# Chunks of 64 in place of blocks of 128 in the gated linear attention of a hybrid encoder layer

## The chip, the cores and the metric

One Trainium2 chip, one of its cores. The metric is the device time of one execution in microseconds (us). The kernel before has three runs; one of them was profiled.

## The reference, cut to what matters

One layer over 512 tokens of width 1024 in float32: RMSNorm, a token mixer (windowed attention beside a bidirectional gated linear attention, GLA), a projection, then a mixture of 32 experts, two for each token, and a final RMSNorm. The change touches the GLA alone. It has 4 heads, keys of 64 and values of 128; in each direction every earlier token's value counts by q times k times the decays between them:

```python
cum = jnp.cumsum(ac, axis=2)          # log decays within a chunk of 64
q_dec = qc * jnp.exp(cum)
k_inv = kc * jnp.exp(-cum)
k_end = kc * jnp.exp(cum_last - cum)
scores = jnp.einsum('bnthd,bnshd->bnhts', q_dec, k_inv)
o_intra = jnp.einsum('bnhts,bnshv->bnthv', jnp.where(tri, scores, 0.0), vc)
upd = jnp.einsum('bnshd,bnshv->bnhdv', k_end, vc)
decay = jnp.exp(cum_last[:, :, 0])
def step(state, inp):
    d, u = inp
    return d[..., None] * state + u, state
o_inter = jnp.einsum('bnthd,bnhdv->bnthv', q_dec, s_prev)
```

The backward direction does the same on the flipped sequence with decays of its own and without the token itself. The sum of both is normed, multiplied by a gate and goes on to the output projection.

## The kernel before, in words

There are NT = 4 blocks of P = 128 tokens. The five engines run programs of their own that meet in semaphores. The work around the GLA is in an order written out by hand, `PLAN`: each entry is a name and an index, and every engine walks through the whole list and does its share of an entry, in the list's order. The entries ("F", u), called F0, F1 and so on here, are units of the gate and branch products (float32r matmuls at L663, three for each product; a unit has 24 of them in a gate, 48 in a branch, with 512 columns each). They lie between the GLA's entries:

```
("scores", 2), ("turn", 3), ("upd", 0), ("F", 9), ("scores", 3), ("upd", 1), ("upd", 2), ("upd", 3),
("state", 0), ("state", 1), ("F", 10), ("out", 0), ("out", 1), ("F", 11), ("ty", 0), ("ty", 1), ("out", 2), ("out", 3), ("F", 12)
```

The GLA's steps for a block b, with both directions side by side (forward on partitions 0 to 63, backward on 64 to 127):

- `cum` (TensorE, L831): four matmuls with triangular constants give the summed log decays; ScalarE's `ecums` (L1219 to L1221) takes exponentials into `e12` and `kend`; VectorE's `decayed` (L1510) and POOL (L571) multiply q and k into them. In the kernel before the decays are measured from the middle of the block, so that a block has one set of scores.
- `turn` (L656): transposes, copied by ScalarE's `qk_evac` (L1225, L1230) into `qdT` and `kiT`.
- `scores` (L853): for each head and, within it, each direction one matmul with 64 rows. VectorE's `masked` (L1520) copies what the masks let through into `S_all`.
- `updates` (L866): for each of 4 heads one matmul of 128 rows and 128 columns, which gives what the block adds to the states, into PSUM bank 2 or 3 in turn. From the third block on it waits for `u_out`. VectorE's `u_evac` (L1536) takes it out of PSUM with the decay multiplied in.
- `state_forward` (L1546) and `state_backward` (L1554), VectorE: the recurrence over the states `st`, four instructions of 64x128 a step, each step behind the one before (`link` waits for it). `between` (L1527) is the decay from the middle of a block to that of the next. The last backward step sets `st_done`, for which `outputs(0)` waits.
- `outputs` (L882, L884): for each head one matmul of `S_all` with the values and one of `qdT` with the state, added up in PSUM. ScalarE takes squares (L1241), POOL the inverse root (L535, L538), VectorE's `normed_gla` (L1575) the product, and `turn_y` (L656) transposes it.

`split_high2` on ScalarE (L1165) and `split_low2` on VectorE (L1475) split the weights of unit u + 2 in the entry of unit u. SyncE loads the weights of the units up to 17; once `yt_done`, `yt_in` and `o_sq` have reached 4 and `br_done` 8 it goes on with the later ones and the expert weights (L446); the last of these wait for `wo_done`, `hn_done` and `g_done`, which TensorE and VectorE set. POOL clears the edge states (L563) after `pv_done` and `tokp_done`. In the attention loop ahead of all this, `logits` (L732 with the full array, L733 with 64 rows) and `values` (L754, whose outputs have 64 partitions) have shapes that the prediction compares with.

## Time and profile before

| | us |
|---|---|
| median of 3 runs | 687.36 |
| the three runs | 692.27, 685.57, 687.36 |
| the profiled execution, its own time | 692.27 |
| its span in the profile | 690.1 |

The profile is of one execution; times in it count from the span's start. A matmul's start is recorded, its end modelled, and a record lasts longer than the distance to the next one, so distances between starts are what counts. Each fp32 matmul is two records: four matmuls are "x8". PE is TensorE, PEld its weight loads, DVE VectorE, ACT ScalarE; L853 is line 853 of the kernel. PEclk is the share of TensorE's full clock that was granted; the tenths of the page are 9 for 90% and more.

### The profile page before, as it was taken

The numbers are of one execution on the slowest core, as the hardware profiler recorded it, in microseconds if no ns is written. First come the engines' busy times: TensorE is split into PE (matmuls) and PEld (weight loads), VectorE is DVE, ScalarE is ACT, GpSimd is POOL, SyncE is SP. The second block draws the span as 40 slices with busy tenths as digits, with TensorE's granted clock in tenths as the row PEclk, the third lists the DMA queues.
The fourth block names the chain that finished last, engine by engine and source line by source line (L and its number), as shares of the span: only waits on it lengthen the run. The fifth ranks groups of instructions, "written<-read, shape, count | busy, mean of one in ns | idle before, by whom it ended". The sixth has DMA issues, their size and how long they took to land.

```text
span 690.1 us, 8708 instructions
## 1 busy us (share of the span) xinstructions
PE 583.5 (85%) x3334; PEld 431.2 (62%) x3335; DVE 252.6 (37%) x538; ACT 208.5 (30%) x402; POOL 95.1 (14%) x125
## 2 busy tenths in 40 slices
PE   3999999998999999999999946999999887777700
PEld 3779877777578877888888843555555444444300
DVE  4554647335333466434452771211211211111034
ACT  3454436345395632422331411110110100000013
POOL 3000404000001101100000212112112111100017
PEclk9999999999978999999999965999999999999965
DMA  7474110202213121268785382999999999999453
GB/s 227 109 242 149 51 50 5 58 0 62 61 31 89 45 57 56 62 216 301 275 354 195 150 338 66 400 420 420 418 419 419 418 420 420 421 420 418 168 231 151
DMA packets 57006, 152.01 MB, mean 220 GB/s; under 512 B 8184, under 2 KB 38160, under 8 KB 44304
## 3 DMA queue, kind: packets, MB, share of 16 engines
q1 hardware_dynamic: 51840, 141.53, 54.2%
q0 software_dynamic: 5008, 9.99, 4.0%
q8 instruction: 19, 0.31, 0.2%
q14 instruction: 11, 0.09, 0.0%
q10 hardware_dynamic: 128, 0.09, 0.0%
HBM read 147.37 MB, written 12.60 MB: 232 GB/s over the span
## 4 chain that ended last, share of the span: by engine, by line
PE 61%; DMA 21%; DVE 8%; SPq 4%; POOL 2%; issue 2%; ACT 1%; POOLq 0%; DVEq 0%; ACTq 0%
PE bank L663 35%; DMA slots<-expert_w_up 13%; PE bank L1004 9%; PE bank L656 4%; DMA slot2b<-expert_w_up 4%; PE bank L1024 4%; SPq L446 2%; DMA w<-w_in 2%; PE bank L754 1%; PE bank L831 1%; POOL zt L647 1%; SPq L399 1%; PE bank L733 1%; DVE den L1464 1%; DMA x_in<-x 1%
## 5 line engine op out<-in xcount | busy, mean ns | idle before, releaser
L1004 PE MATMUL bank<-slots,xgT 128*64 128x256 f32 x704 | 83.4, 395 | 12.1 <-DMA slots<-expert_w_gate 6.0
L1004 PEld LDWEIGHTS bank<-slots,xgT 128*64 128x64 f32 x704 | 53.2, 142 | 45.6 <-issue 13.7
L1475 DVE TENSOR_TENSOR w_low<-w,w_high 128x1024 fp32r<-128x1024 f32 x32 | 39.2, 1226 | 84.3 <-ACT w_high L1165 84.3
L663 PE MATMUL bank<-x_high,w_high 128*128 128x512 f32 x168 | 68.0, 405 | 1.0 <-DVE x_low L1406 1.0
L663 PE MATMUL bank<-x_low,w_high 128*128 128x512 f32 x168 | 66.5, 396 | 0.0
L663 PE MATMUL bank<-x_high,w_low 128*128 128x512 f32 x168 | 66.5, 396 | 0.0
L1758 DVE TENSOR_TENSOR h_sb<-h_silu,bank 128x256 f32<-128x256 f32 x16 | 6.8, 422 | 130.4 <-ACT h_silu L1308 130.4
L1308 ACT ACTIVATE h_silu<-bank 128x256 f32<-128x256 f32 x16 | 6.1, 384 | 150.6 <-PE bank L1004 150.6
L1165 ACT ACTIVATE w_high<-w 128x1024 fp32r<-128x1024 f32 x32 | 33.8, 1055 | 53.6 <-PE bank L663 53.6
L1024 PE MATMUL bank<-slots,hT 128*64 128x512 f32 x176 | 40.2, 598 | 11.2 <-DVE hT L1762 9.3
L663 PE MATMUL bank<-w_high,x_high 128*128 128x420 f32 x128 | 46.6, 364 | 1.5 <-DVE w_low L1397 1.5
L663 PE MATMUL bank<-w_high,x_low 128*128 128x420 f32 x128 | 45.2, 353 | 0.0
L663 PE MATMUL bank<-w_low,x_high 128*128 128x420 f32 x128 | 45.1, 353 | 0.0
L663 PEld LDWEIGHTS bank<-x_high,w_high 128*128 128x128 f32 x168 | 32.2, 192 | 10.1 <-issue 2.1
L663 PEld LDWEIGHTS bank<-x_high,w_low 128*128 128x128 f32 x168 | 32.2, 191 | 7.1
L663 PEld LDWEIGHTS bank<-x_low,w_high 128*128 128x128 f32 x168 | 32.3, 192 | 6.5
L1768 DVE COPY y<-bank 128x512 f32<-128x512 f32 x16 | 11.1, 692 | 65.2 <-PE bank L1024 65.2
L1455 DVE CUSTOM_DVE_ANT_0 s_sb<-bank,bias,sink 128x256 f32<-128x256 f32 (+1 forms) x32 | 17.5, 547 | 46.8 <-PE bank L733 46.7
L1024 PEld LDWEIGHTS bank<-slots,hT 128*64 128x64 f32 x176 | 12.7, 136 | 31.2 <-issue 20.1
L663 PEld LDWEIGHTS bank<-w_high,x_high 128*128 128x128 f32 x128 | 24.0, 188 | 4.2 <-DVE w_low L1397 1.8
L1314 ACT ACTIVATE y<-bank 128x512 f32<-128x512 f32 x16 | 9.6, 597 | 52.2 <-PE bank L1024 52.2
L1091 ACT ACTIVATE w_high<-w 128x512 fp32r<-128x512 f32 (+1 forms) x18 | 18.8, 1068 | 21.0 <-DMA w<-w_in 20.9
(230 smaller groups left out, 1075.5 us busy)
## 6 DMA issues: line engine op xcount, KB each, us to landing
slots<-expert_w_gate SPq DMA_DIRECT2D x22, 1024.0 KB, 22.4
slots<-expert_w_up SPq DMA_DIRECT2D x22, 1024.0 KB
slots<-expert_w_down SPq DMA_DIRECT2D x22, 1024.0 KB, 23.3
slot2a<-expert_w_gate SPq DMA_DIRECT2D x10, 1024.0 KB
slot2b<-expert_w_up SPq DMA_DIRECT2D x10, 1024.0 KB
w<-w_in SPq DMA_DIRECT2D x16, 512.0 KB, 3.9
w<-w_in SPq DMA_DIRECT2D x8, 840.0 KB, 5.4
slot2b<-expert_w_down SPq DMA_DIRECT2D x5, 1024.0 KB
```

What stands on the lines that cost most here:

```text
L399: sp.dma_start(dst, src).then_inc(s["small_in"], 16)
L446: sp.dma_start(parts[slot][i], (g_rows, u_rows, d_rows)[m][:, bass.ds(2 * pair + e, 1), :].rearrange("p e n -> p (e n)")).then_inc(m_in[sl ...
L656: return nc.tensor.transpose(out_, in_, K["ident"][0:n, 0:n])
L663: ins_ = mm(out_, stat[a_], mov[b_], start=first and q_ == 0, stop=last and q_ == 2)
L1004: ins = mm(bank[2][e * SLOTS:(e + 1) * SLOTS, m * FE:(m + 1) * FE], xgT[:, c, e * SLOTS:(e + 1) * SLOTS], gu[m][e][:, c], start=(c == 0), ...
L1024: ins = mm(bank[4 + f][e * SLOTS:(e + 1) * SLOTS, :], hT[:, j, e * SLOTS:(e + 1) * SLOTS], dn[e][:, j, f * 512:(f + 1) * 512], start=(j == ...
L1091: ins_ = A(h, raw, ACT.Copy)
L1165: A(wh2[:, u % 2, :], raw2[:, u % 2, :], ACT.Copy).then_inc(s["hi2_done"], 1)
L1314: A(y_sb[k][:, 0:512], bank[4][:, :], ACT.Copy).then_inc(s["y_outA"], 1)
L1455: V.tensor_tensor_reduce(s_sb[:, i % 2, 0:n], bank[i % 2][:, 0:n], bias[:, h, band], 1.0, sink[:, h:h + 1], ALU.add, ALU.max, mx[:, i % 2: ...
L1475: V.tensor_tensor(wl2[:, u % 2, :], raw2[:, u % 2, :], wh2[:, u % 2, :].bitcast(F32), ALU.subtract).then_inc(s["lo2_done"], 1)
L1768: V.tensor_copy(y_sb[k][:, 512:1024], bank[5][:, :]).then_inc(s["y_outD"], 1)
```

## The change

The GLA goes over chunks of 64 tokens (NCH = 8) with decays measured within the chunk. The masks then have two blocks on the diagonal, and `S_all` is cleared once by POOL for what no mask reaches. In `scores` the directions are the outer loop and the heads the inner one. `updates` makes eight matmuls of 64 rows for a block, first four for its first chunk into bank 2, then four for its second into bank 3, and waits from the second block on for both chunks of the block before. ScalarE copies them out of PSUM (14 copies of 64x512), where VectorE did it (6). VectorE makes 6 forward and 6 backward steps, where there were 2 and 2; `state_links` goes. In `outputs` each head has two matmuls with the state, one for each chunk, of 64 columns. `PLAN` and the place of every tile in memory are unchanged (`st` fills room that was set aside).

```diff
--- before.py
+++ after.py
@@ -27,7 +27,8 @@
 MAXD = 128
 BAND = 3 * P
 GH, GK, GV, RANK = 4, 64, 128, 16
-HALF = P // 2
+CHUNK = 64
+NCH = SEQ // CHUNK
 TAU = 16.0
 NG, NE = 4, 8
 EXPERTS = NG * NE
@@ -56,7 +57,7 @@
 _at = 0
 CONST = {}
 for _name, _w in (("ident", P), ("triF", P), ("triB", P), ("exF", P), ("exB", P),
-                  ("incl", P), ("before", P), ("ones", P), ("iota", P), ("ind", 2), ("key4", NG), ("key8", NE),
+                  ("before", P), ("ones", P), ("iota", P), ("ind", 2), ("key4", NG), ("key8", NE),
                   ("e512", EXPERTS), ("tokval", 2 * NT), ("thr", (ROUNDS - 1) * PAIRS)):
     CONST[_name] = (_at, _at + _w)
     _at += _w
@@ -67,17 +68,17 @@
 
     c = np.zeros((P, CONST_W), np.float32)
     s, t = np.arange(P)[:, None], np.arange(P)[None, :]
+    same = s // CHUNK == t // CHUNK
     put = {
         "ident": s == t,
-        "triF": ((s <= t) * 1.0 - (s < HALF)) / TAU,
-        "triB": ((s >= t) * 1.0 - (s >= HALF)) / TAU,
-        "exF": (s > t) / TAU,
-        "exB": (s < t) / TAU,
-        "incl": s <= t,
+        "triF": (same & (s <= t)) / TAU,
+        "triB": (same & (s >= t)) / TAU,
+        "exF": (same & (s > t)) / TAU,
+        "exB": (same & (s < t)) / TAU,
         "before": s < t,
         "ones": np.ones((P, P)),
         "iota": np.broadcast_to(t, (P, P)),
-        "ind": (s // HALF == np.arange(2)[None, :]) / TAU,
+        "ind": (s // CHUNK == np.arange(2)[None, :]) / TAU,
         "key4": np.broadcast_to(NG - np.arange(NG), (P, NG)),
         "key8": np.broadcast_to(NE - np.arange(NE), (P, NE)),
         "e512": np.broadcast_to(SEQ * np.arange(EXPERTS), (P, EXPERTS)),
@@ -133,8 +134,7 @@
         ss2, rstd2 = sb("ss2", [P, NT]), sb("rstd2", [P, NT])
         ss3, rstd3 = sb("ss3", [P, NT]), sb("rstd3", [P, NT])
         mx, nmx, den, esk = (sb(n, [P, 2]) for n in ("mx", "nmx", "den", "esk"))
-        dec = sb("dec", [P, GH, 2 * NT])
-        between = sb("between", [P, GH, NT - 1])
+        dec = sb("dec", [P, GH, NCH])
         oss, ors = sb("oss", [P, NT, GH]), sb("ors", [P, NT, GH])
         half = sb("half", [P, GH])
         lg = sb("lg", [P, NT, NG + EXPERTS])
@@ -213,11 +213,12 @@
         kend = v3(place_at(at_, "kend", NT * 512), 512)
         at_ += NT * 512
         S_all = v3(place_at(at_, "S_all", NT * 512), 512)
+        S_f = S_all.rearrange("p t n -> p (t n)")
         at_ += NT * 512
         kiT = v3(place_at(at_, "kiT", 2 * 512), 512)
         at_ += 2 * 512
-        st = v3(place_at(at_, "states", NT * 512), 512)
-        at_ += 2 * NT * 512
+        st = v3(place_at(at_, "states", NCH * 512), 512)
+        at_ += NCH * 512
         sigB0 = place_at(at_, "sig0", 512)
         at_ += 512
         MG = at_
@@ -558,10 +559,10 @@
             nc.gpsimd.memset(rT[0:32, :], 1.0).then_inc(s["s_zero"], 1)
             pool.wait_ge(s["pv_done"], NT)
             pool.wait_ge(s["tokp_done"], NGRP * NT)
-            for k, zeros in enumerate((st[0:GK, 0, :], st[GK:P, NT - 1, :])):
+            for k, zeros in enumerate((S_f, st[0:GK, 0, :], st[GK:P, NCH - 1, :])):
                 pool.wait_ge(s["s_zero"], k + 1)
                 nc.gpsimd.memset(zeros, 0.0).then_inc(s["s_zero"], 1)
-            pool.wait_ge(s["s_zero"], 3)
+            pool.wait_ge(s["s_zero"], 4)
 
             for b in range(NT):
                 pool.wait_ge(s["ecum_done"], 3 * (b + 1))
@@ -848,24 +849,25 @@
                 pe.wait_ge(s["kt_out"], b + 1)
                 if b >= 1:
                     pe.wait_ge(s["sc_out"], 2 * b)
-                for h in range(GH):
-                    for d in range(2):
+                for d in range(2):
+                    for h in range(GH):
                         ins = mm(bank[SCB[d]][:, h * P:(h + 1) * P], kiT[d * GK:(d + 1) * GK, b % 2, h * P:(h + 1) * P],
                                  qdT[d * GK:(d + 1) * GK, h, b * P:(b + 1) * P], start=True, stop=True)
-                        if h == GH - 1:
-                            ins.then_inc(s["sc_done"], 1)
+                    ins.then_inc(s["sc_done"], 1)
 
             def updates(b):
 
                 pe.wait_ge(s["kend_done"], b + 1)
                 if b == 0:
                     pe.wait_ge(s["ecum_done"], 3 * NT)
-                if b >= 2:
-                    pe.wait_ge(s["u_out"], b - 1)
-                for h in range(GH):
-                    ins = mm(bank[2 + b % 2][:, h * GV:(h + 1) * GV], kend[:, b, h * P:(h + 1) * P],
-                             tok[:, b, BV_AT + h * GV:BV_AT + (h + 1) * GV], start=True, stop=True)
-                ins.then_inc(s["u_done"], 1)
+                else:
+                    pe.wait_ge(s["u_out"], 2 * b)
+                for c in range(2):
+                    rows = slice(c * CHUNK, (c + 1) * CHUNK)
+                    for h in range(GH):
+                        ins = mm(bank[2 + c][:, h * GV:(h + 1) * GV], kend[rows, b, h * P:(h + 1) * P],
+                                 tok[rows, b, BV_AT + h * GV:BV_AT + (h + 1) * GV], start=True, stop=True)
+                    ins.then_inc(s["u_done"], 1)
 
             def outputs(b):
 
@@ -881,8 +883,10 @@
                     cols = slice(h * GV, (h + 1) * GV)
                     mm(o[:, cols], S_all[:, b, h * P:(h + 1) * P], tok[:, b, BV_AT + h * GV:BV_AT + (h + 1) * GV],
                        start=True, stop=False, skip_group_check=True)
-                    ins = mm(o[:, cols], qdT[:, h, b * P:(b + 1) * P], st[:, b, cols], start=False, stop=True,
-                             skip_group_check=True)
+                    for c in range(2):
+                        ins = mm(o[c * CHUNK:(c + 1) * CHUNK, cols],
+                                 qdT[:, h, b * P + c * CHUNK:b * P + (c + 1) * CHUNK],
+                                 st[:, 2 * b + c, cols], start=False, stop=(c == 1), skip_group_check=True)
                 ins.then_inc(s["o_done"], 1)
 
             def turn_y(b):
@@ -1210,7 +1214,7 @@
 
             def decays():
                 act.wait_ge(s["dk_done"], 1)
-                A(dec[:].rearrange("p h n -> p (h n)"), bank[TB[1]][:, 0:GH * 2 * NT], ACT.Exp).then_inc(s["dec_done"], 1)
+                A(dec[:].rearrange("p h n -> p (h n)"), bank[TB[1]][:, 0:GH * NCH], ACT.Exp).then_inc(s["dec_done"], 1)
 
             def ecums(b):
                 act.wait_ge(s["cum_done"], b + 1)
@@ -1228,6 +1232,17 @@
                 if b >= 2:
                     act.wait_ge(s["sc_done"], 2 * (b - 1))
                 A(kiT[:, b % 2, :], bank[TB[1]][:, :], ACT.Copy).then_inc(s["kt_out"], 1)
+
+            def u_evac(b):
+
+                for c in range(2):
+                    n = 2 * b + c
+                    act.wait_ge(s["u_done"], n + 1)
+                    if n < NCH - 1:
+                        ins = A(st[0:GK, n + 1, :], bank[2 + c][0:GK, :], ACT.Copy)
+                    if n > 0:
+                        ins = A(st[GK:P, n - 1, :], bank[2 + c][GK:P, :], ACT.Copy)
+                    ins.then_inc(s["u_out"], 1)
 
             def silu_gate():
 
@@ -1264,6 +1279,8 @@
                     ecums(i)
                 elif name == "turn":
                     qk_evac(i)
+                elif name == "upd":
+                    u_evac(i)
                 elif name == "out":
                     squares(i)
                 elif name == "ty":
@@ -1512,7 +1529,9 @@
 
             def masked(b):
 
-                for d, m in ((0, "incl"), (1, "exF")):
+                if b == 0:
+                    dve.wait_ge(s["s_zero"], 2)
+                for d, m in ((0, "triF"), (1, "exF")):
                     dve.wait_ge(s["sc_done"], 2 * b + d + 1)
                     mask = K[m].bitcast(U32).unsqueeze(1).to_broadcast([P, GH, P])
                     if d == 1:
@@ -1520,39 +1539,25 @@
                     V.copy_predicated(S_all[:, b, :].rearrange("p (h n) -> p h n", h=GH), mask,
                                       bank[SCB[d]][:, :].rearrange("p (h n) -> p h n", h=GH)).then_inc(s["sc_out"], 1)
 
-            def state_links():
-
-                dve.wait_ge(s["dec_done"], 1)
-                halves = dec[:, :, :].rearrange("p h (b c) -> p h b c", c=2)
-                link(V.tensor_tensor(between[:, :, :], halves[:, :, 0:NT - 1, 1], halves[:, :, 1:NT, 0], ALU.mult))
-
-            def u_evac(b):
-
-                dve.wait_ge(s["u_done"], b + 1)
-                if b == 0:
-                    dve.wait_ge(s["s_zero"], 3)
-                for rows, n, c in ((slice(0, GK), b + 1, 0), (slice(GK, P), b - 1, 1)):
-                    if 0 <= n < NT:
-                        ins_ = V.tensor_tensor(st[rows, n, :].rearrange("p (h n) -> p h n", h=GH),
-                                               bank[2 + b % 2][rows, :].rearrange("p (h n) -> p h n", h=GH),
-                                               bc(dec[rows, :, 2 * n + c], GV), ALU.mult)
-                ins_.then_inc(s["u_out"], 1)
-                dve.wait_ge(s["u_out"], b + 1)
-
             def state_forward(k):
 
+                dve.wait_ge(s["u_out"], k + 1)
+                if k == 1:
+                    dve.wait_ge(s["dec_done"], 1)
                 for h in range(GH):
                     cols = slice(h * GV, (h + 1) * GV)
-                    ins_ = V.scalar_tensor_tensor(out=st[0:GK, k + 1, cols], in0=st[0:GK, k, cols],
-                                                  scalar=between[0:GK, h, k:k + 1],
+                    ins_ = V.scalar_tensor_tensor(out=st[0:GK, k + 1, cols], in0=st[0:GK, k, cols], scalar=dec[0:GK, h, k:k + 1],
                                                   in1=st[0:GK, k + 1, cols], op0=ALU.mult, op1=ALU.add)
                 link(ins_)
 
             def state_backward(n):
+                if n == NCH - 2:
+                    dve.wait_ge(s["u_out"], NCH)
+                    dve.wait_ge(s["s_zero"], 4)
                 for h in range(GH):
                     cols = slice(h * GV, (h + 1) * GV)
                     ins_ = V.scalar_tensor_tensor(out=st[GK:P, n - 1, cols], in0=st[GK:P, n, cols],
-                                                  scalar=between[GK:P, h, n - 1:n], in1=st[GK:P, n - 1, cols],
+                                                  scalar=dec[GK:P, h, n:n + 1], in1=st[GK:P, n - 1, cols],
                                                   op0=ALU.mult, op1=ALU.add)
                 link(ins_)
                 if n == 1:
@@ -1609,14 +1614,12 @@
                     masked(i)
                 elif name == "upd":
 
-                    if i == 0:
-                        state_links()
-                    u_evac(i)
-                    if i in (1, 2):
-                        state_forward(i)
+                    for k in {0: (1,), 1: (2, 3), 2: (4, 5), 3: (6,)}[i]:
+                        state_forward(k)
                 elif name == "state":
 
-                    state_backward(2 - i)
+                    for n in range(NCH - 2, NCH // 2 - 1, -1) if i == 0 else range(NCH // 2 - 1, 0, -1):
+                        state_backward(n)
                 elif name == "out":
                     normed_gla(i)
                 elif name == "ty":
```

## Rows read from the trace of the kernel before

**Rows 1.** The page: totals of TensorE, and its granted clock in 40 slices

```profile
PE 583.5 (85%) x3334; PEld 431.2 (62%) x3335; DVE 252.6 (37%) x538; ACT 208.5 (30%) x402; POOL 95.1 (14%) x125
...
PEclk9999999999978999999999965999999999999965
```

**Rows 2.** Windows by stage: start:end, length, busy by engine, granted clock, DMA share, GB/s

```profile
204.00:254.00 50.00, 50.00 (x277) 42.04 (x275) 23.33 (x38) 27.40 (x37) 6.48 (x8) 0.93 0.25 64
254.00:267.00 13.00, 9.99 (x67) 8.44 (x67) 10.49 (x24) 2.07 (x4) 0.00 (x0) 1.00 0.15 40
...
267.00:287.00 20.00, 20.00 (x130) 17.94 (x130) 9.44 (x22) 8.65 (x39) 4.86 (x8) 1.00 0.19 54
```

**Rows 3.** Chain of waits, 252 to 292 us: start, us, what

```profile
259.01 0.70 DVE states L1536
259.72 0.14 issue
```

**Rows 4.** Timeline of POOL, 186 to 292 us

```profile
214.65 1.64 POOL L571 TENSOR_TENSOR kend<-kend,tok 128x256 f32<-128x256 f32 x2 [34.34 <-ACT kend L1221]
```

**Rows 5.** Groups of instructions: copies of VectorE, memset of POOL; times, mean ns

```profile
L583 POOL MEMSET xg<- 128x1024 f32 x3 | 2.7, 960 | 8.6 <-DMA hn_rows<-hn_st 8.6
...
L1536 DVE TENSOR_TENSOR states<-bank,dec 64x512 f32<-64x512 f32 x6 | 4.1, 686 | 0.1
...
L1494 DVE TENSOR_SCALAR la<-bank 128x512 f32<-128x512 f32 x4 | 2.5, 684 | 0.0
```

**Rows 6.** Timeline of TensorE, 226 to 269 us: start, us, operation

```profile
226.31 0.39 PE L663 MATMUL bank<-x_low,w_high 128*128 128x512 f32 x1
226.53 0.39 PE L663 MATMUL bank<-x_high,w_low 128*128 128x512 f32 x1
226.85 1.16 PE L853 MATMUL bank<-qdT,kiT 64*128 64x128 f32 x16
227.94 1.09 PE L656 MATMUL bank<-cst,e 128*128 128x128 f32 x8
...
259.85 1.13 PE L866 MATMUL bank<-tok,kend 128*128 128x128 f32 x8 [2.71 <-DVE states L1536]
...
266.74 0.46 PE L882 MATMUL bank<-tok,S_all 128*128 128x128 f32 x2 [0.30 <-issue]
...
267.04 0.39 PE L884 MATMUL bank<-states,qdT 128*128 128x128 f32 x2
...
268.38 0.39 PE L884 MATMUL bank<-states,qdT 128*128 128x128 f32 x2
```

**Rows 7.** Timeline of TensorE in the attention loop, 99 to 103 us

```profile
100.22 1.94 PE L754 MATMUL bank<-pT,tok 128*64 128x512 f32 x8
102.08 0.44 PE L732 MATMUL bank<-k_high,q_parts 128*128 128x384 f32 x1
102.46 0.44 PE L733 MATMUL bank<-k_low,q_parts 64*128 64x384 f32 x1
102.83 0.55 PE L656 MATMUL bank<-cst,p_sb 128*128 128x128 f32 x3
```

**Rows 8.** Timeline of ScalarE, 212 to 269 us

```profile
213.42 0.59 ACT L1220 ACTIVATE e<-bank 128x512 f32<-128x512 f32 x1
213.90 0.60 ACT L1221 ACTIVATE kend<-bank 128x512 f32<-128x512 f32 x1
...
268.80 0.28 ACT L1241 ACTIVATE la<-bank 128x128 f32<-128x128 f32 x1 [0.78 <-PE bank L884]
```

**Rows 9.** Timeline of VectorE: the two backward steps

```profile
264.23 2.35 DVE L1554 SCALAR_TENSOR_TENSOR states<-states,between 64x128 f32<-64x128 f32 x8
```

**Rows 10.** Windows at either level of the clock

```profile
190.90:196.50 5.60, 5.60 (x14) 4.44 (x14) 0.78 (x2) 5.53 (x6) 0.00 (x0) 0.50 0.30 87
...
555.10:558.50 3.40, 1.39 (x10) 0.47 (x8) 0.69 (x1) 0.00 (x0) 0.76 (x2) 1.00 1.02 424
558.50:561.90 3.40, 3.40 (x19) 2.43 (x16) 0.00 (x0) 0.00 (x0) 1.67 (x3) 0.50 1.01 419
```

## The prediction

> **What bounds the kernel now.** I read the engine totals first: TensorE is busy 85% of the 690.1 us span and its clock is at the full level nearly everywhere [rows 1]. The table by stage then shows where each engine matters: from 204 to 254 us TensorE has no idle time at all; from 254 to 267 us it is busy 9.99 of 13.00 us while VectorE has 10.49; from 267 to 287 us it is again never idle [rows 2]. The change lies in these 83 us, the gated linear attention (GLA). The chain of waits says what sets the end there: matmuls all through, except for one detour over VectorE (its state copies, L1536) that holds the last `updates` for 2.71 us [rows 3, 6]. So any time added to TensorE's own work between 204 and 287 us is paid in full, and in 254 to 267 us the wait between engines counts.
>
> What follows the GLA hides nothing of a delay: the expert weights are requested by SyncE only after `yt_done`, `br_done`, `wo_done` and the `g_done` of earlier pairs, all of which move with TensorE. The DMA-bound stage starts later by as much and is as long as before. What precedes it is nearly unchanged: the POOL memset of `S_all` (128x2048) is new. POOL takes 0.96 us for 128x1024, so I estimate 1.9 us; POOL's row at 214.65 us has 34.34 us of idle time before it, and the first mask comes later still, behind the scores at 226.85 [rows 4 to 6]. With that cover gone it would cost 1.9 us; I take 0.
>
> **The change part by part.** Every fp32 matmul is two records; full-array ones of 128 columns start 0.112 us apart (from 267.04 to 268.38 there are six groups of two) [rows 6]. The eight scores matmuls of a block, 16 records with 64 rows, take only 1.09 us from 226.85 to the next line's 227.94: the two directions lie on different halves of the rows and run together, 0.112 us for each pair of records, plus 0.2 us to leave the mode [rows 6].
>
> *Scores.* The change puts all four heads of one direction ahead of the other, so neighbours use the same rows. At 0.112 us for each of 16 records the block takes 1.99 us, +0.9. Bounds: 0 (both halves still overlap) to +0.9; I take +0.9, the rate of all same-tile neighbours in the trace. Blocks 0 to 2 stand on TensorE's path: **+2.7 us**. Block 3 is in the chain below.
>
> *Switches of tiling.* Changing between full array and a part of it costs time: in the attention loop L732 (full, 384 columns) is followed by L733 (64 rows) after 0.38 us and that by L656 (full) after 0.37 us [rows 7], where 512 columns of the same type take 0.23 us in a run [rows 6], so 384 would take 0.17: 0.2 us a switch. Into the scores it is less, 0.32 in place of 0.23 us [rows 6]. I take 0.2. The Trainium skill (TensorEngine Tiling, Tiling Modes, Key Properties) has it that a change of the tiling mode drains the engine. The trace agrees, and the sum by it is the same; it speaks against this change, whose outputs change the mode twice a head.
>
> *Updates.* Four matmuls of 128 rows become eight of 64 rows, four for one half of the rows, then four for the other. Block 0 goes from 8 records to 16 of 0.112 us and gets a switch on either side: +0.9 +0.4 = **+1.3 us**. Bounds +0.4 (halves run together) to +1.3.
>
> *Outputs.* Per head one matmul with the state becomes two of 64 columns, for output rows 0 to 63 and 64 to 127. Adjacent matmuls of that kind do run together: L754, eight records of 64 columns and 512 moving elements, takes 1.86 us to the next line [rows 7], where eight one after the other at 0.112 us for 128 would take 3.6. So the two take what the one took, but each head now has two switches: 2 x 0.2 x 4 heads x 4 blocks = **+6.4 us**, all on TensorE's path (VectorE's `normed_gla` follows the outputs at the same distance as before, and `turn_y` has F11 or F12 in front of it). Bounds: 0 (no switch paid) to +10.0 (the two do not pair: 32 records of 0.112 more). I take 6.4, as both rows are for just these shapes.
>
> *The evacuation and the state chain*, from scores 3 at 254.00 in the old frame. The copies out of PSUM move from VectorE (6 of 0.69 us with the decay folded in) to ScalarE (14 of 64x512). ScalarE takes 0.60 us for 512 elements and starts another each 0.49 us; VectorE's rows show the time to go by elements and not by partitions [rows 5, 8]. A matmul's result is ready 0.31 us after its last record's start (268.49, the second of the two at 268.38, to 268.80), and a bank is handed back 0.14 us after the copy [rows 3, 6, 8]. Scores 3 ends 255.89; `updates(1)` has its halves' last records at 256.67 and 257.57, ScalarE copies until 258.07 and 259.05. TensorE now waits in `updates(2)` for `u_out` >= 4: 259.2, records to 260.98 (the first spacing after a wait is 0.2: 266.74 to 267.04 for two), copies to 262.46; `updates(3)` 262.6 to 264.38, copies of chunk 6 to 264.88 and of chunk 7 to 265.37. F10 is queued behind these waits and starts 264.6, not 260.74 (259.85 and eight records [rows 6]). The old wait of 2.71 us is gone, as VectorE's masks no longer stand in front of the copies; two waits of 1.4 to 1.6 us take its place.
>
> Then VectorE. A state step is four SCALAR_TENSOR_TENSOR of 64x128, 1.17 us with its link (two in 2.35) [rows 9]. Before there are 2 forward and 2 backward; now 6 and 6. Forward 1 to 5 lie beside the copies; forward 6 runs 264.98 to 266.15, and the six backward, which depend on one another, take 6 x 1.175 = 7.05, to 273.2. `outputs(0)` starts 0.16 later (as 266.74 stands behind 264.23 + 2.35), 273.36 against 266.74 [rows 6]: **+6.6 us**. F10 (24 matmuls of 0.23 us, 5.5 us) covers the chain only until 270.1, so TensorE idles 3.2 us. Behind the chain on VectorE the split of weights for F12 (L1475) is queued; it has to be done by F12, and F11's stands ahead of the chain, so nobody waits. Bounds: +5.8 (updates' halves overlap) to +7.5 (each wait 0.4 longer).
>
> Sum: 2.7 + 1.3 + 6.6 + 6.4 = **+17.0 us**. Span 690.1 to 707.1; the profiled execution's own time 692.27 to 709.3. That execution is the slowest of the three; for the median I add to 687.36: **704.4 us**, +2.5%. A measurement of this kernel tells about 1% (7 us) from no change.
>
> **The rivals.**
> *The clock falls in the new idle.* The granted clock went to half in 558.5 to 561.9 us, behind a stretch in which TensorE was busy 1.39 of 3.40 us; around the old wait of 2.71 us it stayed full (1.00 in 254 to 267 us) [rows 2, 10]. The new 3.2 us of idle ahead of `outputs(0)` is longer than either. In 190.9 to 196.5 us, at half level, 14 matmuls fill 5.6 us, 0.40 for 0.23 us each, 2.4 us more [rows 10]. A stretch like that would give 706.8. That idle gaps bring the lower level back is also a rule of the Trainium skill (TensorE: Matmul & The Clock Gate, HAM oscillation). Chance 0.25.
> *Halves run together whatever the order.* Scores +0; block 0 of the updates +0.4; in the chain scores 3 and each update 0.9 shorter, but ScalarE's four copies (2.0 us) then pace them: +5.8; outputs +6.4. Together +12.6: 700.0. For it: pairs overlap in L853 and L754 [rows 6, 7]. The Trainium skill (TensorEngine Tiling, Overview, Theoretical Speedup) gives up to twice the rate where a dimension is 64 or less; that rule would lead to this rival's 700.0. Against: in all of these the partner is the next matmul, here it is four away. Chance 0.13.
> *Switches cost nothing where the next weights are ready.* Outputs +0, updates +0.9: +10.2, 697.6. Against: L732 and L733 [rows 7]. Chance 0.07.
> *Not slower.* ScalarE, busy 2.07 of 13.00 us there [rows 2], takes the copies, the 2.71 and 0.30 us waits go, and F10 hides the chain: 684.4. It decides at whether the chain from the last copy to `st_done` fits in F10's 5.5 us; I count 8.3, and it would need free switches and pairs too. Chance 0.03.
> That the pieces come out so small that it ends within 1%: 0.02. That the change does not do what it says I see no room for: each count is fixed by the loops.
>
> **How the numbers follow.** The forecast has 0.50; its own range is 700 to 708. With the clock rival's 706.8 at one end and the 700.0 and 697.6 of the next two at the other, 697 to 710 leaves out the last 0.05 and about 0.1 of tails. Slower by over 1% are forecast, clock, pairs and switches: 0.95. Of the 0.03 for not slower 0.02 is faster by over 1% and 0.01 within it; with the 0.02 of small pieces, within 1% has 0.03.
>
> **What would show it.** Right: L853 blocks of 2.0 us in place of 1.09; updates of 16 records; outputs of about 3.4 us a block in place of 1.79; TensorE idle for ScalarE twice and then about 3 us for VectorE, with 24 backward instructions in the chain. Wrong: pairs of records 0.01 us apart in scores or updates, a granted clock of 0.5 between 270 and 290 us, or outputs starting as F10 ends.

## The result and the profile after

The changed kernel takes 708.98 us (median of 5 runs, 706.1 to 713.37) where the kernel before takes 687.36 us (median of 5, 685.57 to 692.27). The ratio is 1.0311, with a 95% interval of 1.0269 to 1.0355: slower by 3.1%, 21.6 us. The forecast was 704.4 us, in a range of 697 to 710.

The page of the changed kernel's profile, its totals and its clock, to be held against [rows 1]:

```profile
span 705.8 us, 8881 instructions
...
PE 598.0 (85%) x3398; PEld 438.4 (62%) x3399; DVE 258.6 (37%) x563; ACT 216.4 (31%) x416; POOL 96.7 (14%) x126
...
PEclk9999999999999976999999985899999999999965
```

TensorE's share stays at 85%, so the totals tell nothing. The clock row does. A digit is 17.6 us; the 7 and 6 in the 15th and 16th (247 to 282 us) are new, and the 7 and 8 that [rows 1] has in the 12th and 13th, ahead of the GLA, are gone. The table by stage shows it (the columns are those of [rows 2]):

```profile
205.00:254.50 49.50, 49.47 (x281) 41.36 (x280) 25.07 (x41) 30.06 (x42) 6.66 (x8) 0.97 0.25 65
...
257.10:267.30 10.20, 8.67 (x38) 7.40 (x38) 6.61 (x25) 4.03 (x7) 0.00 (x0) 0.50 0.07 21
267.30:272.40 5.10, 3.79 (x17) 2.77 (x15) 4.88 (x17) 1.27 (x2) 0.00 (x0) 1.00 0.00 0
274.20:282.00 7.80, 7.80 (x36) 4.54 (x36) 1.12 (x4) 1.14 (x8) 1.23 (x2) 0.50 0.20 67
```

The clock is at its half level, 1.2 GHz, from 257.1 to 267.3 us and again from 274.1 to 284.4 us. In [rows 2] it was 1.00 all through these stages.

TensorE's records of the changed kernel, in order (start, length, what, and in brackets the idle time before), answer to [rows 6]:

```profile
221.96 1.71 PE L854 MATMUL bank<-qdT,kiT 64*128 64x128 f32 x16
223.60 0.66 PE L657 MATMUL bank<-cst,e 128*128 128x128 f32 x4
...
251.65 1.38 PE L854 MATMUL bank<-qdT,kiT 64*128 64x128 f32 x13
252.76 0.37 PE L868 MATMUL bank<-tok,kend 64*128 64x128 f32 x1
252.86 0.27 PE L854 MATMUL bank<-qdT,kiT 64*128 64x128 f32 x1
...
256.51 2.60 PE L868 MATMUL bank<-tok,kend 64*128 64x128 f32 x16 [2.04 <-ACT states L1244]
260.64 3.06 PE L868 MATMUL bank<-tok,kend 64*128 64x128 f32 x16 [1.53 <-ACT states L1244]
...
272.47 0.46 PE L884 MATMUL bank<-tok,S_all 128*128 128x128 f32 x2 [1.38 <-issue]
272.86 0.44 PE L887 MATMUL bank<-states,qdT 128*64 128x128 f32 x4
...
276.65 0.80 PE L884 MATMUL bank<-tok,S_all 128*128 128x128 f32 x2
277.38 0.70 PE L887 MATMUL bank<-states,qdT 128*64 128x128 f32 x4
```

A block of scores takes 1.64 us to the next line's start where it took 1.09. There are two waits for ScalarE's copies, of 2.04 and 1.53 us. The outputs start at 272.47. At 276.65 a head's two groups last 0.80 and 0.70 us, at 272.47 0.46 and 0.44: the same instructions on either side of the clock's fall at 274.1.

VectorE of the changed kernel, in the same columns, shows what the outputs wait for:

```profile
264.02 1.13 DVE L1549 SCALAR_TENSOR_TENSOR states<-states,dec 64x128 f32<-64x128 f32 x4 [2.29 <-ACT states L1244]
265.18 7.13 DVE L1559 SCALAR_TENSOR_TENSOR states<-states,dec 64x128 f32<-64x128 f32 x24
```

The six backward steps end at 272.31, 0.16 us ahead of the outputs. The bracket of the outputs says "issue", which names nobody; the distance to VectorE's end does. Ahead of the steps VectorE itself has waited 2.29 us for ScalarE.

ScalarE's copies behind `updates(1)`, whose matmuls are those of L868 from 252.76 on:

```profile
253.95 0.59 ACT L1242 ACTIVATE states<-bank 64x512 f32<-64x512 f32 x1 [0.65 <-PE bank L868]
254.55 0.59 ACT L1244 ACTIVATE states<-bank 64x512 f32<-64x512 f32 x1
255.17 0.59 ACT L1242 ACTIVATE states<-bank 64x512 f32<-64x512 f32 x1
255.77 0.59 ACT L1244 ACTIVATE states<-bank 64x512 f32<-64x512 f32 x1
```

They start 0.61 us apart on average. The last ends at 256.36 and `updates(2)` starts at 256.51.

**Where the time went**, from the starts of the stages on TensorE in the two profiles, in us (the columns: from what to what, before, after, difference, and the difference with the clock at its full level):

| stage | before | after | diff. | full clock |
|---|---|---|---|---|
| scores 0 (226.85; 221.96) to update 0 | 20.68 | 22.38 | +1.7 | +1.7 |
| update 0 to scores 3 | 6.47 | 7.31 | +0.8 | +0.8 |
| scores 3 (254.00; 251.65) to outputs 0 | 12.74 | 20.82 | +8.1 | +6.8 |
| outputs 0 and 1 | 3.57 | 9.59 | +6.0 | +2.7 |
| F11, to `turn_y(0)` (L656; L657) | 5.56 | 6.65 | +1.1 | 0.0 |
| outputs 2 and 3 | 3.50 | 6.20 | +2.7 | +2.7 |
| sum | | | +20.4 | +14.7 |

The first two turns of `turn_y`, between F11 and outputs 2, take 0.87 us in both. The last column is taken from the experiment `a_fill`, below, in whose profile the clock does not fall in these stages. So in these profiles, one of each kernel, the changed instructions cost 14.7 us and the clock another 5.7 (1.3, 3.3 and 1.1 us in three stages). The spans differ by 15.7 us only, since the profile of after reached scores 0 4.9 us earlier, in 40.90 us from 181.06 against 45.74 us from 181.11, over code that is the same: there the clock was at half level for 3.4 us in after and twice for 6.8 us in before. The medians, with more runs behind them, differ by 21.6, near the stages' 20.4.

### The profile page after: what moved, and what is told of

Read it like the earlier page. It is cut to its first block, busy times and chain, and to the rows that moved or that the text cites. A ratio compares the mean times of both kernels' runs of the same rounds, so it can differ in the third digit from the quotient of the medians.

```text
span 705.8 us, 8881 instructions
## 1 busy us (share of the span) xinstructions
PE 598.0 (85%) x3398; PEld 438.4 (62%) x3399; DVE 258.6 (37%) x563; ACT 216.4 (31%) x416; POOL 96.7 (14%) x126
## 4 chain that ended last, share of the span: by engine, by line
PE 62%; DMA 21%; DVE 7%; SPq 3%; POOL 2%; issue 2%; ACT 2%; POOLq 0%; ACTq 0%; DVEq 0%
PE bank L664 35%; DMA slots<-expert_w_up 12%; PE bank L1008 9%; PE bank L657 4%; DMA slot2b<-expert_w_up 4%; PE bank L1028 4%; DMA w<-w_in 2%; SPq L447 2%; PE bank L755 1%; POOL zt L648 1%; PE bank L884 1%; SPq L400 1%; PE bank L734 1%; PE bank L832 1%; PE bank L887 1%
## 5 line engine op out<-in xcount | busy, mean ns | idle before, releaser
L1008 PE MATMUL bank<-slots,xgT 128*64 128x256 f32 x704 | 81.5, 388 | 12.4 <-DMA slots<-expert_w_up 5.8
L664 PE MATMUL bank<-x_high,w_high 128*128 128x512 f32 x168 | 67.6, 402 | 1.0 <-DVE x_low L1423 1.0
L664 PE MATMUL bank<-x_low,w_high 128*128 128x512 f32 x168 | 66.3, 394 | 0.0
L664 PE MATMUL bank<-x_high,w_low 128*128 128x512 f32 x168 | 66.1, 393 | 0.0
L1028 PE MATMUL bank<-slots,hT 128*64 128x512 f32 x176 | 41.9, 619 | 9.4 <-DVE hT L1765 9.4
L664 PE MATMUL bank<-w_high,x_high 128*128 128x420 f32 x128 | 46.6, 364 | 2.0 <-DVE w_low L1414 2.0
L664 PE MATMUL bank<-w_high,x_low 128*128 128x420 f32 x128 | 45.2, 353 | 0.0
L664 PE MATMUL bank<-w_low,x_high 128*128 128x420 f32 x128 | 45.1, 352 | 0.0
L664 PEld LDWEIGHTS bank<-x_high,w_high 128*128 128x128 f32 x168 | 32.0, 190 | 10.1 <-issue 2.0
L664 PEld LDWEIGHTS bank<-x_high,w_low 128*128 128x128 f32 x168 | 32.0, 190 | 7.0
L664 PEld LDWEIGHTS bank<-x_low,w_high 128*128 128x128 f32 x168 | 32.0, 190 | 6.5
L664 PEld LDWEIGHTS bank<-w_high,x_high 128*128 128x128 f32 x128 | 24.0, 188 | 4.7 <-DVE w_low L1414 2.3
```

The source lines that it names most:

```text
L664: ins_ = mm(out_, stat[a_], mov[b_], start=first and q_ == 0, stop=last and q_ == 2)
L1008: ins = mm(bank[2][e * SLOTS:(e + 1) * SLOTS, m * FE:(m + 1) * FE], xgT[:, c, e * SLOTS:(e + 1) * SLOTS], gu[m][e][:, c], start=(c == 0), ...
L1028: ins = mm(bank[4 + f][e * SLOTS:(e + 1) * SLOTS, :], hT[:, j, e * SLOTS:(e + 1) * SLOTS], dn[e][:, j, f * 512:(f + 1) * 512], start=(j == ...
```

## The experiments

Each ratio is against the kernel before on the same chip (medians of 688.24, 688.46 and 685.88 us in three sittings). "Block" is the distance from a group's start to the next line's.

**a_scores: the loops of the scores put back, and nothing else.**

```diff
-                for d in range(2):
-                    for h in range(GH):
+                for h in range(GH):
+                    for d in range(2):
```

> The changed kernel with the scores loop as before (heads outside, directions inside). Theory (neighbouring matmuls run together only if they lie on different halves of the rows): the scores block goes from 1.64 us, as in the changed kernel's trace, back to 1.09 us, the rest stays; 4 x 0.55 = 2.2 us less, about 707 us. Rival (the order makes no difference, the block is longer for another reason): 1.64 us a block and about 709 us.

Measured 702.59 us, 1.0233 [1.0174, 1.0293]. Its TensorE:

```profile
221.13 1.16 PE L854 MATMUL bank<-qdT,kiT 64*128 64x128 f32 x16
222.22 1.09 PE L657 MATMUL bank<-cst,e 128*128 128x128 f32 x8
```

The block is back at 1.09 us from 1.64: the order is what it costs, 0.55 us a block and 2.2 in all. The rest of the gain has the size of the second fall of the clock (4.4 us in the table above): in this profile the clock is at half from 255.1 to 265.4 us, but not again in the outputs. The four runs fall apart into 698.7 and 699.1 us (mean granted clock 0.950 and 0.946) and 706.1 and 707.0 us (0.938 and 0.941).

**a_updates: the two halves of the updates by turns.**

```diff
-                for c in range(2):
-                    for h in range(GH):
+                for h in range(GH):
+                    for c in range(2):
```

> The changed kernel with the update matmuls of the two chunks taking turns (heads outside, chunks inside), so that neighbours lie on different halves of the rows. Theory: an update block goes from 1.64 us to about 1.1 us. Block 0 saves 0.5 us; in the later blocks both chunks are ready at once and ScalarE's four copies of 0.6 us, one after the other, set the pace, so that 0.5 to 1 us is saved in the whole chain: about 707.5 us. Rival (updates cannot run together, as both halves write the same columns): still 1.64 us a block, 709 us.

Measured 709.53 us, 1.03 [1.0266, 1.0335]: nothing gained that the runs can tell, where I had expected 1 to 1.5 us. The block went from 1.64 to 1.09 us (at 248.77, L664 following at 249.86), but outputs 0 start 21.0 us behind scores 3, as in after (20.8). ScalarE's copies and VectorE's chain set the pace there.

**a_outputs: the tiling mode changed twice a block and not twice a head.** The four full-array matmuls of a block come first, then the eight of 64 columns.

```diff
                        start=True, stop=False, skip_group_check=True)
+                for h in range(GH):
+                    cols = slice(h * GV, (h + 1) * GV)
                     for c in range(2):
```

> The changed kernel, but each block's outputs has first the four full-array matmuls and then the eight of 64 columns: 2 changes of the tiling mode a block in place of 8, the same matmuls. Theory (a change of mode costs 0.15 to 0.2 us): a block at full clock goes from 3.12 us to about 2.1 us; 4 us less in all, about 705 us. Rival (the small matmuls themselves are dear, their two halves do not run together): about 3.1 us as before, 709 us.

Measured 699.23 us, 1.0157 [1.0116, 1.0198]. In this order each head's first matmul starts the sums of the bank anew, so the sums of heads 0 to 2 lose their first product. The number of matmuls is the same. Its TensorE, and the window of its outputs:

```profile
276.30 1.16 PE L884 MATMUL bank<-tok,S_all 128*128 128x128 f32 x8
277.38 1.09 PE L889 MATMUL bank<-states,qdT 128*64 128x128 f32 x16
278.41 0.50 PE L664 MATMUL bank<-ya_high,w_high 128*128 128x512 f32 x1
...
274.20:284.00 9.80, 9.79 (x72) 8.19 (x73) 4.07 (x10) 2.32 (x17) 2.44 (x4) 1.00 0.16 54
```

A block takes 1.09 + 1.02 us (276.30 to 277.38, to 278.41) in place of 3.10: six of eight switches are gone for 1.0 us a block, 4.0 in all. The ratio is 0.0154 below that of after, some 10.6 us. Most of the other 6.6 us is the clock's: it does not fall in the outputs of this profile, and the second fall costs 4.4 us in the table above. Some 2 us stay without a cause; the medians are of different chips and four or five runs.

**a_orders and a_orders2: all three orders at once.** In the first the sums of heads 0 to 2 lose their first product as in a_outputs; in the second only the first head starts the sums, and all products are kept.

```diff
-                       start=True, stop=False, skip_group_check=True)
+                       start=(h == 0), stop=False, skip_group_check=True)
```

> The three orders of matmuls at once (scores, updates, outputs) in the changed kernel. Theory: the savings add up, 2.2 + 1 to 1.5 + 4 = 7 to 8 us less than the changed kernel, 701 to 702 us; what is left over the kernel before (some 14 us) is more matmuls (2 us), the copies' waits and the state chain, and the clock. Rival (the clock's level decides, not the orders): within 3 us of 709.

> The three orders at once, as in a_orders, but in outputs only the first head's matmul starts the bank and the others add to it, so that the sums of all heads are kept. Theory: same matmuls at the same pace as a_orders, 698.5 us (697 to 700). Rival (the flags change the pace): away from it by more than 3 us.

Measured 698.44 us, 1.0146 [1.0123, 1.0168], and 696.73 us, 1.0144 [1.0105, 1.0182]. They agree, and a_orders2 is the best form of the change here that computes all of it: still 1.4% behind before. The 14.7 us of the full clock, less 2.2 for the scores and 4.0 for the outputs, leave 8.5, and with before's 685.88 us that makes 694.4; a_orders2 has 2.3 us more, and its profile has the clock at half from 256.7 to 263.6 and from 270.4 to 273.8 us. The wait ahead of the outputs is longer here (2.66 us), as F10 ends sooner.

**b_outputs: the term of the outputs alone, in the kernel before.** The matmul with the state is cut in two of 64 columns, with the same state for both.

```diff
-                    ins = mm(o[:, cols], qdT[:, h, b * P:(b + 1) * P], st[:, b, cols], start=False, stop=True,
+                    for c in range(2):
+                        ins = mm(o[c * HALF:(c + 1) * HALF, cols], qdT[:, h, b * P + c * HALF:b * P + (c + 1) * HALF],
```

> The kernel before with one edit: in outputs the matmul with the state is cut into two of 64 columns, with the same state for both, so the result is the same. Theory (two changes of tiling mode a head, the two halves together): a block goes from 1.79 us to 3.15 us, as in the changed kernel at full clock; 4 x 1.35 = 5.4 us more than before, 693.6 us. Rival (small matmuls are hidden by the pipeline, and the changed kernel's outputs are long for its states and waits): 688 us.

Measured 693.15 us, 1.0068 [1.0039, 1.0097], +4.7 us. Its TensorE:

```profile
261.19 0.46 PE L882 MATMUL bank<-tok,S_all 128*128 128x128 f32 x2 [0.27 <-issue]
261.58 0.44 PE L885 MATMUL bank<-states,qdT 128*64 128x128 f32 x4
261.95 0.49 PE L882 MATMUL bank<-tok,S_all 128*128 128x128 f32 x2
262.37 0.44 PE L885 MATMUL bank<-states,qdT 128*64 128x128 f32 x4
```

A head takes 0.76 to 0.79 us, a block 3.14 against 1.79 before (half of what two blocks take): (3.14 - 1.79) / 8 = 0.17 us a switch. In a_outputs a block with two switches takes 2.11 us, and 1.79 + 2 x 0.17 is 2.13. The four records of L885 take 0.37 us to the next line, with one switch in it: the two matmuls run together, else they would take 4 x 0.112 and the switch. By the Trainium skill (TensorEngine Tiling, Tiling Modes, Key Properties), changing the mode drains the engine; these rows agree, and give its price.

**a_fill: TensorE kept busy in its waits.** f32r matmuls of 512 columns into a bank that nobody reads: 6 behind each of `updates(1)` and `updates(2)`, 13 behind F10.

```diff
+            def fill(n):
+                for _ in range(n):
+                    mm(bank[4][:, :], xh[:, 0, 0:P], xh[:, 0, :], start=True, stop=True)
...
+                    if i == 10:
+                        fill(13)
...
+                    if i in (1, 2):
+                        fill(6)
```

> The changed kernel with filler: TensorE makes 6 matmuls of 512 columns into a bank that nobody reads behind updates 1 and 2, and 13 behind F10, where it would stand idle. Theory (it is the fall of the granted clock behind the updates, and again at the outputs, that takes the time beyond my sum): the clock stays at the full level from 250 to 300 us, F10 takes 5.5 us in place of 8.8, outputs 0 and 1 together 6.3 in place of 9.6, F11 5.6 in place of 6.65; the extra work costs nothing and 5 to 6 us go: 703 us. Rival (the clock is only a sign of the waits, which are what costs): filler can only add, 709 us or more.

Measured 705.67 us, 1.0255 [1.0205, 1.0306]. The stages of its profile, whose run took 699.68 us:

```profile
204.00:257.00 53.00, 52.60 (x315) 44.45 (x315) 27.04 (x45) 32.69 (x46) 6.67 (x8) 1.00 0.24 62
257.10:267.30 10.20, 9.74 (x60) 8.06 (x61) 7.91 (x29) 4.04 (x7) 0.00 (x0) 1.00 0.14 42
267.30:278.00 10.70, 10.09 (x66) 6.82 (x64) 5.84 (x18) 2.69 (x10) 1.23 (x2) 1.00 0.15 49
```

and its VectorE:

```profile
264.39 7.13 DVE L1567 SCALAR_TENSOR_TENSOR states<-states,dec 64x128 f32<-64x128 f32 x24
```

With the waits filled the clock stays full. Scores 3 to outputs 0 take 19.51 us, outputs 0 and 1 6.27, F11 5.60, against 20.82, 9.59 and 6.65. The backward steps take 7.13 us here as in after, where TensorE's clock was at half in the first 2.1 us of them: VectorE does not follow TensorE's clock. But the filler doesn't do it in every execution: of six runs three took 699.7, 699.8 and 703.8 us, and three 707.6 to 708.8 (mean granted clocks 0.948 to 0.955 and 0.944 to 0.946). Only the first was profiled; where the clock fell in the slower ones is open.

**a_fill_upd: the filler behind the updates only.**

> The changed kernel with filler behind updates 1 and 2 only. Theory (each stretch of idle time brings the lower level on behind it, where it falls right): F10 runs at full level and then ends 3 to 4 us before the state chain, so the clock falls at the outputs in many executions: the profile shows F10 in 5.6 us, outputs 0 and 1 partly at half, 704 to 708 us. Rival (only the updates of 64 rows bring the clock down): full level at the outputs too, 701 us or less.

Measured 707.74 us, 1.0304 [1.0265, 1.0342]. Its stages:

```profile
257.00:267.00 10.00, 9.56 (x59) 7.84 (x58) 7.72 (x28) 4.03 (x7) 0.00 (x0) 1.00 0.09 28
267.60:270.80 3.20, 0.07 (x1) 0.00 (x0) 3.13 (x12) 1.54 (x2) 0.00 (x0) 1.00 0.00 0
270.80:282.00 11.20, 10.80 (x49) 6.39 (x49) 2.60 (x6) 1.14 (x8) 1.23 (x2) 0.50 0.15 47
```

The two falls have different places. With the updates' waits filled, F10 runs at the full level and ends at 267.6 us. Then the idle ahead of the outputs is a little longer than the prediction's 3.2 us, 3.53, and at its end the clock falls to half: outputs 0 and 1 take 10.8 us and F11 6.76. Filling the first wait alone buys nothing.

**a_steps: four of the six backward steps left out (n = 5 to 2), so that the states of these chunks are not summed up.**

```diff
-                    for n in range(NCH - 2, NCH // 2 - 1, -1) if i == 0 else range(NCH // 2 - 1, 0, -1):
+                    for n in (NCH - 2,) if i == 0 else (1,):
```

> The changed kernel with four of the six backward state steps left out (16 of VectorE's 24 instructions, 4.7 us of the chain). Theory: with the clock at half F10 ends only 1.4 us before the chain does, so outputs 0 starts at most 1.4 us earlier and the rest of the 4.7 us brings nothing: 707.5 to 709 us. Rival (my forecast's: F10 ends 3 us before the chain): 3 us less, 706 us; if the chain stood alone, 704.3.

Measured 701.01 us, 1.0171 [1.0121, 1.0222], where I had expected 707.5 to 709. I had counted as gain only the idle of 1.4 us ahead of the outputs, and left the second fall in place. The stages of its profile:

```profile
258.20:268.40 10.20, 8.67 (x37) 7.31 (x34) 6.59 (x24) 4.04 (x7) 0.00 (x0) 0.50 0.05 13
268.60:271.70 3.10, 3.10 (x15) 2.55 (x14) 0.00 (x0) 0.00 (x0) 0.00 (x0) 1.00 0.00 0
271.80:283.00 11.20, 11.20 (x71) 8.02 (x70) 4.07 (x10) 3.83 (x18) 2.44 (x4) 1.00 0.15 47
```

The first fall is as in after. F10 ends as the outputs start, at 271.74 us, and there is no second fall. That theory fell: without the idle ahead of the outputs the clock stays up in them, at the same first fall.

**a_fill_steps: both, the filler behind the updates and the four steps left out.**

> The changed kernel with filler behind updates 1 and 2 only (6 matmuls each) and four of six backward steps left out. Theory: clock full, F10 at full speed right behind updates 3, outputs 0 right behind F10, about 16 us after scores 3 starts, against 20.8 in the changed kernel, and the outputs at full level: 20.8 - 16.2 = 4.6, and 3.3 + 1.1 for the outputs and F11, so 9 us less than the changed kernel, 700 us. Rival (the clock falls all the same): 705 or more.

Measured 697.89 us, 1.0142 [1.0089, 1.0194]. Scores 3 to outputs 0 take 15.80 us, from 251.54 to 267.34, and the granted clock is 1.00 from 249 to 285 us, through the outputs. This puts the price of the chain's length at the full level at 19.51 - 15.80 = 3.7 us: four steps of 1.19 us are 4.75, and F10 covers the rest.

**a_orders_fill: all three orders with the filler.**

> a_orders2 with the filler of a_fill (6 matmuls behind updates 1 and 2, 13 behind F10). Theory: at full clock my sum is what remains: scores and update 0 at +0.4, the chain +6 (scores 3 and updates 1.6 us shorter, but paced by ScalarE's copies), outputs 4 x 0.3: some 8 us over before, 696 us; the filler's own gain over a_orders2 is 2 us or so. Rival (filler delays more than the clock gives): above a_orders2.

Measured 695.81 us, 1.0147 [1.0107, 1.0187], no better than a_orders2 by the ratio, where I had expected 2 us from the filler. Its six runs lie between 692.63 and 701.18 us. The clock is full in its profile, from 249 us through the outputs, and scores 3 to outputs 0 take 19.28 us; a_orders2 takes 20.21, with the clock's fall and no filler. The filler behind update 1 holds nothing back: from update 1 to update 2 it is 3.65 us in both (250.22 to 253.87, and 251.07 to 254.72), as ScalarE's copies set that pace. The profiles differ by a microsecond there, the medians by as much, and the ratios not at all.

**b_masks: the kernel before, with VectorE's masks of block 3 behind the state chain.**

```diff
-                    masked(i)
+                    if i < NT - 1:
+                        masked(i)
...
+                    if i == 1:
+                        masked(NT - 1)
```

> The kernel before with one edit: VectorE makes the last block's masks (1.5 us) behind the state chain and not ahead of the state copies, for which updates 3 waits. Theory (VectorE's list of work sets both the 2.71 us wait and the start of outputs 0): updates 3 starts 1.4 us sooner, outputs 0 too: 1.4 us less, 687 us, which is within the noise of the times but shows in the profile. Rival (F10's end sets the outputs): 0.3 us.

Measured 685.54 us (median of 12), 0.9975 [0.9952, 0.9997]. Its TensorE:

```profile
255.88 1.13 PE L866 MATMUL bank<-tok,kend 128*128 128x128 f32 x8 [1.28 <-DVE states L1536]
```

The wait that [rows 6] has at 2.71 us is 1.28 us, and scores 3 to outputs 0 take 11.31 us in place of 12.74, 1.4 less. So VectorE's list of work sets both that wait and the start of the outputs. The ratio to the kernel before is 0.25% below 1, at the edge of what the runs can tell.

**The falls side by side.** The clock in the outputs against the idle ahead of them, from each profile's bracket at the first matmul of `outputs(0)`:

| profile | idle us | half level in the outputs |
|---|---|---|
| a_steps, a_fill_steps | none | no |
| a_fill | 0.61 | no |
| a_scores | 0.86 | no |
| a_orders_fill | 1.14 | no |
| after | 1.38 | yes |
| a_outputs | 1.56 | no |
| a_orders | 2.39 | yes |
| a_orders2 | 2.66 | yes |
| a_fill_upd | 3.53 | yes |
| a_updates | 3.56 | yes |

Longer idle goes with the fall, and in the middle (1.38 and 1.56) either comes out. That may be why runs of a_scores lie in two groups; only one of them was profiled. Idle gaps bring the lower level back by the Trainium skill (TensorE: Matmul & The Clock Gate, HAM oscillation) as well, and this table agrees in that, with a fall behind 1.38 us of idle. But idle is not all of it: up to the outputs a_outputs is the program of after, waits longer and keeps the clock, while in after it falls at 274.1, 1.6 us into outputs that change the mode eight times a block. Whether these switches add to the second fall was not tried by itself. With the same outputs and an idle of 0.27 us b_outputs stays at the full level, so they do not bring it about alone.

The first fall is plainer. The seven profiles of the changed kernel without filler behind the updates (after, a_scores, a_updates, a_outputs, a_orders, a_orders2, a_steps) all have it between the start of `updates(2)` and that of `updates(3)`; the four with that filler have none there. Whether the 64-row matmuls add to it, beside the waits around them, was not tried by itself.

## Why the prediction was right, and where it missed

Direction, place and size held: slower by 2.5% forecast and by 3.1% measured, inside 697 to 710. The forecast's own range of 700 to 708 ends 1 us below. That the time came so near has luck in it: a fall of the clock that cost 5.7 us was not in the sum, and the sum's other terms were 2.3 us too high. The steps:

- *The step that failed is the clock.* It stood as a rival, with a chance of 0.25 and +2.4 us, for the idle ahead of the outputs alone; it happened, and cost 5.7. The forecast put the waits of 1.4 to 1.6 us inside the updates down as idle time alone, beside an old wait of 2.71 us at a clock of 1.00. They came as 2.04 and 1.53 us, with one update of 64-row matmuls between them, and the clock fell at 257.1, behind the first. That slowed F10, which by covering more of the chain shortened the idle ahead of the outputs to 1.38 us; it fell there again all the same. Of the prediction's own signs of being wrong this is one: a granted clock of 0.5 between 270 and 290 us. I had also priced one stretch at half level by 14 matmuls of 512 columns, where the second fall covered 7.8 us of outputs, and some of F11.
- *The sum without the clock* was 17.0 and measured 14.7, from three terms. Scores: 0.9 a block forecast, 0.55 measured, 2.7 against 1.7 (a_scores confirms it). The bound of 0 from pairs that overlap was given, and the truth lies between. Pairs of records 0.01 us apart, another of its signs, came too, at the boundary to `updates(1)` (252.97 and 252.98). Update 0: 1.3 against 0.8, for the same reason. Outputs: 0.2 a switch against 0.17, 6.4 against 5.4 (b_outputs).
- *Scores 3 to outputs 0* was right: +6.6 forecast, +6.8 with the clock full. The backward steps were counted as 7.05 us and took 7.13; the outputs start 0.16 us behind them, as counted; the idle at the full clock is 3.5 us (a_fill_upd), 3.2 in the forecast. Errors that offset are in it: ScalarE's copies start 0.61 us apart and not 0.49 (the row that the prediction went by has 0.48), and an update takes 1.6 us at the full clock (a_fill) and not up to 1.99.
- *The pairs in the outputs* and the free memset were right. POOL cleared `S_all` from 179.15 us on, in 1.81 us, then the edge states, and stood idle for 28.72 us behind them; the first mask came at 224.8.
- *The rivals:* halves running together whatever the order would have left blocks of 1.09 us and has 1.64: refuted, though of the 0.9 us that it saves a block 0.35 is there. Free switches: refuted by 0.17 us. Not slower: the chain behind the last copy is what it was counted as, and F10 does not hide it.

## What to carry to other kernels

When a change puts several short waits on TensorE, ask for its clock at each, not only at the longest, and price a fall by all that runs behind it: it can cost as much as the largest term of the instruction count. Order matmuls on parts of the array so that neighbours use different parts, and change the tiling mode once a block and not once a head; together that takes the ratio from 1.0311 to 1.0144 here, the clock's part in it included, with no work left out. Where such an order mixes the matmuls of several sums in one PSUM bank, let only the first of them start the bank, as a_orders2 does. A chain of small steps that another engine must run to its end is worth only what sticks out behind the work that covers it.

## What the runs showed of the hardware that was not expected

- fp32 matmuls on one half of the rows, issued behind four on the other half, are not held back until those are through. In after the second direction's first record starts 0.55 us behind the first direction's first, beside its fifth record, so that a block takes 1.64 us where one after the other would be 1.99. At the boundary of scores 3 and update 1 the records of L854 and L868 start by turns (252.76, 252.86): two different lines run together.
- ScalarE's copies of 64x512 that alternate between two halves and banks start 0.61 us apart; those of 128x512 that the prediction went by started 0.48 apart.
- Runs of one kernel differ by a per cent, the longer ones mostly at a lower mean granted clock. Those of after go from 706.1 us at 0.941 to 713.4 us at 0.932.
